# Layer two's grouped heads: the softmax scaling moves from GpSimd to ScalarE, and the reciprocals move ahead of the rotary work

### What is the reference?

```python
def gqa_attend(q, k, v):
    s = jnp.einsum('bqkgd,btkd->bkgqt', q * ATTN_SCALE, k).astype(jnp.float32)
    p = jax.nn.softmax(s, axis=-1).astype(v.dtype)
    return jnp.einsum('bkgqt,btkd->bqkgd', p, v)
```

### What does the change do?

For layer two alone, GpSimd no longer scales the probabilities of the grouped heads. ScalarE does it right behind the two exponentials of an item, as an activation with the function Identity and the reciprocal as its scale, and signals the same semaphore. VectorE takes an item's two reciprocals before the even slot's work (which holds rotary steps for some items) where it took them after it. Layer one and the differential heads stay as they were.

```diff
@@ GpSimd
-                scale_probs(0, 0)
+                if l == 0:
+                    scale_probs(0, 0)
                 for g, (j, i, q, k0) in enumerate(items):
-                    if g + 1 < len(items) and items[g + 1][0] < 4:
+                    if l == 0 and g + 1 < len(items) and items[g + 1][0] < 4:
                         scale_probs(g + 1, items[g + 1][3])
@@ ScalarE
+            def scale_probs(g, k0):
+
+                n = TOK if k0 == 0 else CTX
+                for m in range(2):
+                    s = 2 * (g % 2) + m
+                    c.step("scaled")
+                    act.wait_ge(S("recip"), c.at("scaled") + 2 * len(attention_items(0)))
+                    fn(PR[:, s, 0:n], PR[:, s, 0:n], ACT.Identity, scale=RL[:, s:s + 1], bias=EC[:, 2:3], sem="pg")
@@ ScalarE
                 exp(0, 0, 0)
                 exp(1, 0, 0)
+                if l:
+                    scale_probs(0, 0)
                 for g, (j, i, q, k0) in enumerate(items):
                     after = items[g + 1] if g + 1 < len(items) else None
                     turned_hi((l, g, 0), PTS[0], P * (i % 2), k0)
                     if after:
                         exp(0, g + 1, after[3])
                         exp(1, g + 1, after[3])
+                        if l and after[0] < 4:
+                            scale_probs(g + 1, after[3])
@@ VectorE
                     turned_lo((l, g, 0), PTS[0], P * (i % 2), k0)
+                    if l and after and after[0] < 4:
+                        gqa_probs(g + 1, after[3])
                     if j < 4:
                         slot(j + 1, 2 * i)
                     if after and after[0] < 4:
-                        gqa_probs(g + 1, after[3])
+                        if l == 0:
+                            gqa_probs(g + 1, after[3])
                     elif after:
                         diff_probs(l, g + 1, after[3])
```

### What does the profiler show before the change?

The page is one execution under the profiler, slowest core; times in us unless marked ns, Lnnn a source line. Parts: engine busy times, 40 slices in busy tenths (PEclk is TensorE's granted clock), DMA queues, the critical chain, the costliest instruction groups (busy, mean ns, idle before and its releaser), DMA issues.

```text
span 2396.5 us, 32833 instructions
## 1 busy us (share of the span) xinstructions
PE 2312.8 (97%) x12832; PEld 2079.9 (87%) x12832; DVE 1360.9 (57%) x2068; ACT 1016.1 (42%) x1991; POOL 854.9 (36%) x593
## 2 busy tenths in 40 slices
PE   7999999999999989999999999989999998999999
PEld 3888899999999989999999997778878877888887
DVE  5555576689986754654343347657888944111111
ACT  4556576653242342212212237656754354422222
POOL 2556322100024423443343335752220154444443
PEclk9999999999999999999999999999999999999999
DMA  6100111023124514433343421111113333333333
GB/s 251 46 25 27 36 36 45 28 77 97 60 80 126 183 49 131 132 114 124 123 136 98 128 97 54 36 32 42 52 35 97 103 95 110 97 97 97 97 97 97
DMA packets 134666, 208.96 MB, mean 87 GB/s; under 512 B 12529, under 2 KB 66033, under 8 KB 134385
## 3 DMA queue, kind: packets, MB, share of 16 engines
q1 hardware_dynamic: 134512, 206.86, 26.9%
HBM read 202.62 MB, written 4.19 MB: 86 GB/s over the span
## 4 chain that ended last, share of the span: by engine, by line
PE 80%; DVE 12%; ACT 4%; issue 2%; DMA 1%; POOL 1%; SPq 0%; DVEq 0%; ACTq 0%
PE acc L717 21%; PE acc L719 20%; PE acc L718 20%; DVE X L1840 5%; PE sco L916 3%; PE aux L718 3%; PE aux L719 3%; PE aux L717 3%; PE aux L929 2%; PE acc L951 2%; DVE NM L1752 1%; DVE RB L1706 1%; ACT M L1181 1%; PE aux L894 1%; DVE WLO L1706 1%
## 5 line engine op out<-in xcount | busy, mean ns | idle before, releaser
L610 POOL TENSOR_TENSOR WLO<-STG,WHI 128x512 fp32r<-128x512 f32 (+2 forms) x500 | 691.9, 1405 | 1415.3 <-ACT WHI L1177 1250.8
L717 PE MATMUL acc<-H,WHI 128*128 128x384 f32 (+2 forms) x1976 | 714.0, 361 | 30.3 <-ACT M L1181 12.1
L719 PE MATMUL acc<-H,WLO 128*128 128x384 f32 (+2 forms) x1976 | 696.5, 352 | 0.0
L718 PE MATMUL acc<-H,WHI 128*128 128x384 f32 (+2 forms) x1976 | 696.2, 352 | 0.0
L1177 ACT ACTIVATE WHI<-STG 128x512 fp32r<-128x512 f32 (+2 forms) x616 | 330.4, 585 | 392.5 <-PE acc L719 353.7
L717 PEld LDWEIGHTS acc<-H,WHI 128*128 128x128 f32 x1976 | 375.4, 190 | 61.7 <-issue 16.8
L719 PEld LDWEIGHTS acc<-H,WLO 128*128 128x128 f32 x1976 | 374.9, 190 | 25.3
L718 PEld LDWEIGHTS acc<-H,WHI 128*128 128x128 f32 x1976 | 375.6, 190 | 24.0 <-issue 0.2
L717 PE MATMUL acc<-RB,WHI 128*128 128x384 f32 (+1 forms) x816 | 288.6, 354 | 3.2 <-DVE RB L1706 1.4
L719 PE MATMUL acc<-RB,WLO 128*128 128x384 f32 (+1 forms) x816 | 287.6, 352 | 0.0
L718 PE MATMUL acc<-RB,WHI 128*128 128x384 f32 (+1 forms) x816 | 287.6, 352 | 0.0
(11 more groups left out here) (160 smaller groups left out, 2836.6 us busy)
## 6 DMA issues: line engine op xcount, KB each, us to landing
STG<-in_w_fi SPq DMA_DIRECT2D x176, 256.0 KB, 2.7
M<-in_w_mod SPq DMA_DIRECT2D x56, 512.0 KB, 4.4
STG<-in_w_in SPq DMA_DIRECT2D x104, 256.0 KB, 2.6
STG<-in_w_gate SPq DMA_DIRECT2D x96, 256.0 KB, 2.7
STG<-in_w_fo SPq DMA_DIRECT2D x64, 256.0 KB, 2.7
STG<-in_w_br SPq DMA_DIRECT2D x96, 128.0 KB, 2.1
FIRST<-in_w_mod SPq DMA_DIRECT2D x8, 1024.0 KB, 19.9
SOONB<-in_w_mod SPq DMA_DIRECT2D x16, 512.0 KB, 3.9
```

Of the source, the lines that this page charges most:

```text
L610: nc.gpsimd.tensor_tensor(WLO[:, s, a:a + w], STG[:, g, a:a + w], WHI[:, s, a:a + w].bitcast(F32), ALU.subtract).then_inc(S("w_split"), 1)
L717: nc.tensor.matmul(dst, lh, rh, start=first, stop=False)
L718: nc.tensor.matmul(dst, lh, rl, start=False, stop=False)
L719: return nc.tensor.matmul(dst, ll, rh, start=False, stop=last)
```

### What were the times without the change?

| | value |
|---|---|
| median of 3 runs | 2394.72 us (2394.17 to 2395.23) |
| the profiled execution | 2398.28 us, its span 2396.5 us |
| TensorE matmul busy | 2312.8 us (97%) |
| VectorE busy | 1360.9 us (57%) |
| ScalarE busy | 1016.1 us (42%) |
| GpSimd busy | 854.9 us (36%) |
| GpSimd's scaling (L621), both layers | 156.8 us in 80 instructions, mean 1972 ns |
| 1505 to 1536 us: matmul, VectorE, ScalarE, GpSimd busy | 29.10, 21.44, 20.93, 23.34 of 31.00 us |

### What was expected?

TensorE was taken to bound the stage of layer two's grouped heads. The terms summed as -2 + 4.8 + 3.1 + 1.3 = +7.2 us, giving a forecast of 2401.5 us, range 2394 to 2408.

### Faster or slower?

New time over old: 1.0086, so slower.

The changed kernel takes 2414.35 us (median of 4 runs, 2412.19 to 2417.61), the kernel before took 2394.44 us beside it: a ratio of 1.0086, 95% interval 1.0069 to 1.0104. That is 19.9 us slower.

The account below looks back on a forecast made before the run.

Parts of the forecast that it names:

- Gone: 2 us of waits for GpSimd's scaling, all at the first items: Layer two's first grouped items: TensorE's waits on GpSimd's scaling, 3.7 us before weight loads, 1.1 before matmuls; 2 us credited.
- Added: two passes of 1.65 us for each item: ScalarE, behind each item's exponentials: two 128x768 passes, priced from a 0.84 us copy, make what follows about 1.65 us later.
- Two places of a head where it shows: 3 x 1.6 and 3 x 1.05 us: Query tile's evacuation, three heads times 1.6 us, 4.8 us; finishing of next head's queries, three times 1.05 us, 3.1 us.
- One evacuation near the end: 1.3 us: One evacuation near 1608 us in the trace adds 1.3 us.
- GpSimd's splits come earlier, and TensorE waits for none: Layer two's grouped heads: GpSimd's weight splits come earlier, but TensorE waits for none of them there; no term in the sum.
- The reciprocals' place: little: VectorE's reciprocals ahead of the rotary work spare ScalarE longer waits for VectorE, but take little off TensorE's path; no size given.

### Why was the prediction wrong?

The kernel became slower by 19.9 us (2394.44 to 2414.35) where 2401.5 us was forecast, within 2394 to 2408. The direction and the place were right, the time lay outside the range; the sum was too small by a factor of nearly three, and its largest missing term wasn't in it at all.

**The main cause** is that the scaling moved onto ScalarE where that engine had no gap (in the kernel before it ran without one from 1546.36 to past 1550.04 us), and TensorE waits there for what comes behind it: of 18.3 us that the stage of layer two's grouped heads lost in the trace, 11.6 us come with the two scaling passes that ScalarE now runs for each item. A head has two places where TensorE waits for it: the evacuation of the query tile, and the finishing of the next head's queries (below, an interval is the time from one item's scores to the next item's that holds this work). With the passes kept but GpSimd's weight split held behind VectorE's rotary work, the three heads' evacuation intervals were longer than before by 2.59, 1.76 and 1.76 us and the finishing intervals by 1.34, 1.35 and 1.35 us, together 10.15 us, and one more evacuation interval near the end by 1.43 us. With the passes also shrunk to one column of 768, the kernel fell from 2408.84 to 2398.86 us, and 9.3 of these 11.6 us were gone from the trace. The other 2.3 us come with the one-column pair, which still takes 0.74 us, and with the reciprocals' new place, which these runs don't part.

**The second cause, which the prediction lacked,** is 5.2 us: GpSimd, no longer busy with scaling, splits a weight tile just when VectorE does the rotary multiplications. Two of them take 1.62 and 1.77 us in place of 0.69 each, in each of three heads. With that split alone made to wait, the multiplications went back to 0.69 us and the kernel from 2414.35 to 2408.84 us (from 19.9 to 16.3 us above the kernel before that was measured beside it); in its trace the three finishing intervals were 1.74, 1.75 and 1.75 us shorter.

The Trainium skill has this in "SBUF — State Buffer", section "Who interferes with whom": a VectorE instruction with both inputs in SBUF contends with a GpSimd instruction that reads SBUF, and the order of issue decides which of them blocks. For GpSimd's subtraction the trace agrees, 1.62 and 1.77 against 0.69 us, and a VectorE multiplication that began ahead of the split (1552.31 against 1552.39 us, in the kernel before) took 0.69 us. For GpSimd's multiplication by a column of scalars it agrees in part. In the kernel before a pair of these ran from 1548.03 to 1552.42 us, and the two VectorE multiplications that began 0.8 and 1.4 us after the start of its second instruction took 0.69 us each. With the reciprocals moved alone, a VectorE multiplication that began 0.31 us after the start of such an instruction (1521.78 against 1521.47 us) took 1.13 us, 0.44 us longer than alone, and a subtraction that began 0.69 us after the start of the second (1524.34 against 1523.65 us) took 0.76 us in place of 0.68. In both cases VectorE was held until some 0.75 us into GpSimd's 2.2 us, and not after that. Here the measurement decides.

Step by step, as the prediction had them:

- *Gone: 2 us of waits for GpSimd's scaling, all at the first items.* Failed. Behind these waits stood others. The first three intervals of the stage took 4.34, 5.50 and 8.31 us before; with the passes at one column and the split held they took 4.34, 5.34 and 8.85. At most 0.16 us came back: TensorE then waited 0.96 us for VectorE's remainders where its matmuls had waited 0.51 and 0.60 us for GpSimd. The longest of the waits, 1.21 us, lay at 1592.10 us and not at the first items; its interval took 15.53 us before and after.
- *Added: two passes of 1.65 us for each item.* The mechanism was right, the size too small. The price was read from a plain copy of that shape (0.84 us), but the passes take a column as scale and another as bias, and the pair took 1.96 us. The kernel before had the better rows (timeline): the square of 128x512, without such columns, took 0.59 us and the activation of the same size with two of them 0.79 us. The Trainium skill, "ScalarE: Activation LUTs", section "What ACT_TABLE_LOAD costs", gives 186 ns + 0.833 ns an element, some 93 ns for each pointer operand, and 93 ns of overlap back to back: an estimate of 1.93 us for the pair, and the trace agrees with 1.96.

```profile
1548.90 0.59 ACT L1181 ACTIVATE M<-acc 128x512 f32<-128x512 f32 x1
...
1549.37 0.79 ACT L1181 ACTIVATE M<-acc,EC,V 128x512 f32<-128x512 f32 x1
```

- *Two places of a head where it shows: 3 x 1.6 and 3 x 1.05 us.* Right places; they measured 6.1 us (2.59 + 1.76 + 1.76) and 4.0 us with the contention taken away, 10.15 where 7.9 stood. The first head's 2.59 holds a wait of 0.76 us for VectorE's remainders (XP) that the other heads lack, and which went with the passes at one column. Two slips of the sum are small beside this: 1.65 us less the gap of 0.5 us is 1.15 and not 1.05, and 2394.72 + 7.2 is 2401.9.
- *One evacuation near the end: 1.3 us.* Right, 1.43 us with the split held.
- *GpSimd's splits come earlier, and TensorE waits for none.* This is the step that failed most. It asked who waits for GpSimd, not whom GpSimd disturbs, and so left out 5.2 us. The row was in the trace of the kernel before, in the last head, where GpSimd had nothing to scale at that moment (timeline):

```profile
1594.84 2.99 POOL L610 TENSOR_TENSOR WLO<-STG,WHI 128x512 fp32r<-128x512 f32 x2 [0.81 <-ACT WHI L1177]
...
1595.61 1.07 DVE L1706 TENSOR_TENSOR G<-G,K 128x512 f32<-128x512 f32 x1
...
1596.61 1.77 DVE L1706 TENSOR_TENSOR M<-M,K 128x512 f32<-128x512 f32 x1
```

- *The reciprocals' place: little.* It was little, but by itself a loss: 2395.16 us against 2392.58 us, and the three finishing intervals of its trace were 1.15 us longer in all. There GpSimd's scaling, begun earlier, slowed a VectorE multiplication from 0.68 to 1.13 us, and in the changed kernel GpSimd doesn't scale in these heads.

Within the stage the terms add up: 10.15 + 5.24 + 1.43 - 0.16 = 16.7 of 18.3 us. The remaining 1.6 us are the balance of other intervals, longer and shorter, which mostly goes with TensorE's granted clock. After and before, the interval that follows one head's finishing interval; the columns are the window, its length, busy time of the engines with their instructions, and then the granted clock:

```profile
1536.60:1544.30 7.70, 7.36 (x44) 6.22 (x44) 3.08 (x6) 4.49 (x9) 0.00 (x0) 0.78 0.00 0
```

```profile
1528.80:1535.50 6.70, 5.76 (x44) 4.77 (x44) 4.01 (x8) 4.68 (x11) 4.38 (x3) 1.00 0.00 0
```

The clock fell behind an idle time of 2.78 us, for part of the interval to its lower level of 1.2 GHz (0.50 from 1537 to 1540 us), and the interval took 7.68 in place of 6.73 us. It did so after two of three such idle times (7.68 and 7.27 us; the third, 2.77 us of idle, was followed by 6.73 us), and with the split held after one of three (7.55 us, then 6.72 us twice). Another interval, near 1570 us, had the low clock before and not after (16.16 and 14.84 us), which took 1.32 us off the loss, so part of this is chance.

**What stays open:** with one column in the passes and the split held, the kernel's median was still 6.3 us above the kernel before (2398.86 to 2392.58), while the stage in its trace was only 2.1 us longer; with the reciprocals moved alone it was 2.6 us above, with 1.15 us in the finishing intervals. The traces can't place the rest. The stage began anywhere from 1467.66 to 1472.10 us in six traces, and the kernel before and the one with one column and the split held had the same span, 2396.5 us, in their profiled executions. The clock alone doesn't account for it: of the kernel before, the executions with a mean granted clock of 0.993 or more had a median of 2391.0 us and the others 2394.1 us, but with one column and the split held the same two groups had 2396.2 and 2399.5 us, so some 5 us remain in either. No run here tells whether that is more than scatter.

### What carries over to other kernels?

Before work is taken from an engine, ask what that engine will do with the time and beside whom it will do it: here an idle GpSimd was worth next to nothing to TensorE and cost VectorE 2 us in each head. Before work is put on an engine, look at what stands directly behind it in that engine's order, not at the engine's busy share (ScalarE was busy 42% of the span before), and take its price from a row with the same kinds of operands. A wait that a change removes is worth only the gap to the next wait behind it: 4.8 us of listed waits gave back 0.16 us.

### What did the runs show of the hardware that was not expected?

Whether GpSimd slows VectorE depends on the instruction and on the moment. Behind the start of its two-input subtraction of 128x512, VectorE's two-input multiplications took 1.62 and 1.77 us (0.69 alone), and the pair of subtractions 2.99 us (2.52 alone). Beside its multiplication of 128x768 by a column (2.2 us) they took 0.69 us when they began 0.8 and 1.4 us into it, and 1.13 us when one began 0.31 us into it (in each of three heads, with the reciprocals moved alone): held for the first 0.75 us, free for the rest. Why is not shown.

An activation of a single column on ScalarE isn't cheap: a pair of them took 0.74 us, against 1.96 us for a pair of 768 columns.
